# Projection tiles of z, q, o and the gates moved from the projection stage into the steps of the scans

**Trace summary.** The page is one execution under the profiler, slowest core; times in us unless marked ns, Lnnn a source line. Parts: engine busy times, 40 slices in busy tenths (PEclk is TensorE's granted clock), DMA queues, the critical chain, the costliest instruction groups (busy, mean ns, idle before and its releaser), DMA issues. The chain is left out here.

```text
span 1018.4 us, 14660 instructions; the slowest of 8 cores (1009.1 to 1018.4 us)
## 1 busy us (share of the span) xinstructions
PE 871.4 (86%) x5579; PEld 770.7 (76%) x5579; DVE 537.1 (53%) x921; ACT 449.6 (44%) x910; POOL 170.9 (17%) x170
## 2 busy tenths in 40 slices
PE   4599999989999999999988278747479698999997
PEld 2278999978988999988865268636369697898895
DVE  2534457575223334301005176437875857999997
ACT  4343433222134744412112472328564447777674
POOL 0400000000000111110124020204234520111110
PEclk9799999999998999999999587768779999999999
DMA  8832544554545677713228454465145334566670
GB/s 263 266 124 90 171 127 136 164 171 164 171 161 196 178 219 225 218 42 91 85 87 192 126 120 160 125 176 154 46 148 197 123 118 166 206 230 232 223 248 24
DMA packets 69238, 162.02 MB, mean 159 GB/s; under 512 B 6608, under 2 KB 32608, under 8 KB 68528
## 3 DMA queue, kind: packets, MB, share of 16 engines
q1 hardware_dynamic: 63472, 140.17, 45.1%
q0 software_dynamic: 5696, 20.91, 5.3%
HBM read 140.69 MB, written 20.36 MB: 158 GB/s over the span
## 5 line engine op out<-in xcount | busy, mean ns | idle before, releaser
L1024 DVE TENSOR_TENSOR wl<-raw,wh 128x1024 fp32r<-128x1024 f32 x58 | 71.0, 1226 | 186.3 <-ACT wh L904 186.2
L273 PE MATMUL acc<-uh,wh 128*128 128x274 f32 (+3 forms) x616 | 165.2, 323 | 2.5 <-issue 2.5
L273 PE MATMUL acc<-uh,wl 128*128 128x274 f32 (+3 forms) x616 | 162.8, 319 | 0.0
L273 PE MATMUL acc<-ul,wh 128*128 128x274 f32 (+3 forms) x616 | 162.8, 319 | 0.0
L273 PEld LDWEIGHTS acc<-uh,wh 128*128 128x128 f32 x616 | 115.0, 192 | 17.1 <-issue 16.9
L273 PEld LDWEIGHTS acc<-ul,wh 128*128 128x128 f32 x616 | 116.0, 191 | 0.0
L273 PEld LDWEIGHTS acc<-uh,wl 128*128 128x128 f32 x616 | 115.6, 191 | 0.0
L904 ACT ACTIVATE wh<-raw 128x1024 fp32r<-128x1024 f32 x58 | 61.4, 1060 | 113.7 <-DMA raw<-in_w_in_ch 105.8
L2595 PE MATMUL acc_o<-a_hi,wh_o 128*128 128x274 f32 x192 | 59.4, 310 | 13.1 <-DVE a_lo L2621 10.9
L3024 DVE SCALAR_TENSOR_TENSOR y<-gp,par,y 128x128 f32<-128x128 f32 (+1 forms) x176 | 66.9, 389 | 3.4 <-ACT gp L2919 1.4
L2595 PE MATMUL acc_o<-a_lo,wh_o 128*128 128x274 f32 x192 | 57.2, 298 | 0.0
(11 more groups left out here) (415 smaller groups left out, 1900.5 us busy)
## 6 DMA issues: line engine op xcount, KB each, us to landing
raw<-in_w_in_ch SPq DMA_DIRECT2D x53, 512.0 KB, 5.1
raw_u<-in_w_up SPq DMA_DIRECT2D x44, 512.0 KB, 4.5
raw<-in_w_ada SPq DMA_DIRECT2D x38, 512.0 KB, 6.5
raw<-in_w_o SPq DMA_DIRECT2D x24, 512.0 KB, 4.4
raw_d<-in_w_down SPq DMA_DIRECT2D x22, 512.0 KB, 4.5
scr_xbc<-branch POOLq DMA_DIRECT2D x10, 576.0 KB, 8.8
raw<-scr_xbc SPq DMA_DIRECT2D x9, 640.0 KB, 6.7
wa<-in_w_ada SPq DMA_DIRECT2D x10, 512.0 KB, 12.1
```

Of the source, the lines that this page charges most:

```text
L273: ins = pe.matmul(acc[:, bank, 0:n], w, act[:, kt, t0:t0 + n], start=(kt == 0 and s), stop=(last_k and e))
L1024: dve.tensor_tensor(lo, w, hi.bitcast(F32), ALU.subtract).then_inc(lo_done, 1)
```

**Starting point.**

| what | value |
|---|---|
| median of 3 runs | 1020.78 us (1020.65 to 1063.18) |
| profiled execution, span of its slowest core | 1018.4 us |
| spans of the 8 cores | 1009.1 to 1018.4 us |
| TensorE matmul busy | 871.4 us (86%) |
| TensorE weight load busy | 770.7 us (76%) |
| VectorE busy | 537.1 us (53%) |
| ScalarE busy | 449.6 us (44%) |
| GpSimd busy | 170.9 us (17%) |
| DMA | 162.02 MB, mean 159 GB/s |

**Reference program.**

```python
u = rmsnorm(h, norm_mix) * (1.0 + scale1) + shift1
proj = u @ w_in                     # 1024 -> 6720 columns
z, xbc, dt_raw, q, k, v, o, i_raw, f_raw, gates = split(proj)
xbc = silu(dwconv1d(xbc))           # then x, B, C of the SSD branch
y_f, s_f = ssd_chunked(xs, dt[:, :, 0], A[0], Bm, Cm, ssd_s0[:, 0])
y_b, s_b = ssd_chunked(flip(xs), ...)
y = rmsnorm((y_f + flip(y_b) + d * xs) * silu(z), ssd_norm)
h_f, C_f, n_f, m_f = mlstm_chunked(q * DK**-0.5, k, v, ig, fg, ...)
h_b, ... = mlstm_chunked(flip(q), flip(k), flip(v), ...)
hm = rmsnorm(h_f + flip(h_b), ml_norm) * sigmoid(o)
mix = (sigmoid(g_ssd) * (y @ w_o_ssd) + sigmoid(g_ml) * (hm @ w_o_ml)) @ w_out
h = h + gate1 * mix                 # then the ConvFFN sub-layer and a last rmsnorm
# returned: h of context and latent tokens, and the context's final states
# (s, C, n, m), both directions
```

**Patch.** The 36 tiles of 274 columns leave the projection stage. 9 of them are made in the SSD states stage, 13 in the SSD forward pass, 6 in the mLSTM states stage and 8 in the mLSTM forward pass, one to a step: TensorE's 24 matmuls are put in as two halves, ScalarE's eviction and weight copy and VectorE's subtraction beside them. For that the split input (uh, ul) stays in memory over all scans, and the scans' buffers are laid into its columns that no tile reads any more. z, o and the mLSTM gate are kept in memory; only q and the SSD gate are still stored. Silu and sigmoid are applied to whole buffers later. SyncE no longer waits for a final state at the end of a state block; GpSimd does in the block that follows. The scans clamp and exponentiate the loaded lines in place, with no separate buffers. The loads of k, v and the cached state, which SyncE issued during the SSD forward pass, are issued at the start of the mLSTM states stage, and the SSD states stage has one transposition buffer in place of two. The gate steps of the projection stage move from between its last tiles to between the v jobs.

```diff
-TX, TK, TQ, TZ, TO, TG = 1, 13, 17, 21, 29, 37
+TX, TK, NT = 1, 13, 17
 TC = TX + 10
-NT = 53
+MZ, MQ, MO, MS, MG, MT = 0, 8, 12, 20, 28, 36
...
+def mix_load(sp, a, mx, n):
+    if n >= RING:
+        sp.wait_ge(mx["w_hi"], n - RING + 1)
+        sp.wait_ge(mx["w_lo"], n - RING + 1)
+    src = a["w_in_ch"][NT + n] if n < MT else a["w_o"][n - MT]
+    sp.dma_start(mx["raw"][:, n % RING, :, :], src).then_inc(mx["raw_in"][n % RING], 16)
+def mix_high(act, mx, n):
+    act.wait_ge(mx["raw_in"][n % RING], 16 * (n // RING + 1))
+    if n >= MIX_RING:
+        act.wait_ge(mx["done"], n - MIX_RING + 1)
+    act.activation(mx["wh"][:, n % MIX_RING, :, :], mx["raw"][:, n % RING, :, :], ACT.Copy).then_inc(mx["w_hi"], 1)
+def mix_low(dve, mx, n):
+    dve.wait_ge(mx["w_hi"], n + 1)
+    dve.tensor_tensor(mx["wl"][:, n % MIX_RING, :, :], mx["raw"][:, n % RING, :, :],
+                      mx["wh"][:, n % MIX_RING, :, :].bitcast(F32), ALU.subtract).then_inc(mx["w_lo"], 1)
+def mix_product(pe, mx, n, half):
+    if half == 0:
+        pe.wait_ge(mx["w_hi"], n + 1)
+        pe.wait_ge(mx["w_lo"], n + 1)
+        if n >= 2:
+            pe.wait_ge(mx["out"], n - 1)
+    cols = slice(S0, S0 + M)
+    for kt in range(4 * half, 4 * half + 4):
+        wh, wl = mx["wh"][:, n % MIX_RING, kt, :], mx["wl"][:, n % MIX_RING, kt, :]
+        for j, (w, x) in enumerate(((wh, "uh"), (wh, "ul"), (wl, "uh"))):
+            m = pe.matmul(mx["acc"][:, n % 2, 0:M], w, mx[x][:, kt, cols], start=(kt == 0 and j == 0),
+                          stop=(kt == KD - 1 and j == 2))
+    if half:
+        m.then_inc(mx["done"], 1)
...
+def mix_out(act, mx, n):
+    act.wait_ge(mx["done"], n + 1)
+    src = mx["acc"][:, n % 2, 0:M]
+    scale = 1.0
+    if n < MQ:
+        dst = mx["gate"][:, n - MZ, :]
+    elif MO <= n < MS:
+        dst = mx["og"][:, n - MO, :]
+    elif n >= MG:
+        dst = mx["gate"][:, n - MG, :]
+    else:
+        j = mix_spilled(n)
+        if j >= MIX_OUT:
+            act.wait_ge(mx["stored"][j % MIX_OUT], mix_stored(j - MIX_OUT))
+        dst = mx["ob"][:, j % MIX_OUT, :]
+        scale = DK ** -0.5 if n < MO else 1.0
+    act.activation(dst, src, ACT.Copy, scale=scale).then_inc(mx["out"], 1)
...
+def mix_store(sp, scr, mx, n):
+    if not (MQ <= n < MO or MS <= n < MG):
+        return
+    j = mix_spilled(n)
+    src, sem = mx["ob"][:, j % MIX_OUT, :], mx["stored"][j % MIX_OUT]
+    sp.wait_ge(mx["out"], n + 1)
+    if n < MO:
+        sp.dma_start(scr["qk"][j][:, 0:SEL], src[:, 0:SEL]).then_inc(sem, 16)
+        sp.dma_start(scr["qk"][j][:, CTX:Q], src[:, SEL:M]).then_inc(sem, 16)
+    else:
+        sp.dma_start(scr["gate"][:, n - MS, :], src).then_inc(sem, 16)
...
+        f = {"x": [stripe(mx, n) for n in range(NC)],
+             "xdt": [[stripe(mx, 7 + 2 * n + d) for d in range(2)] for n in range(2)],
+             "line": [stripe(mx, 11 + n).rearrange("p (d i) t -> p d i t", d=2) for n in range(LINE_RING)],
+             "xw": stripe(mx, 14), "dful": stripe(mx, 15),
...
-            sp.dma_start(f["z"][:, :, :], scr["z"]).then_inc(f["z_in"], 16)
-            sp.wait_ge(st_used, 2)
-            sp.dma_start(o["ssd"], fin[:, :, :]).then_inc(o["stored"], 16)
-            sp.wait_ge(o["stored"], STORED["ssd"])
+            for n in range(NA):
+                mix_load(sp, a, mx, n + RING)
...
+                if n == 5:
+                    sp.wait_ge(st_used, 2)
+                    sp.dma_start(o["ssd"], fin.rearrange("p (d i) n -> p d i n", d=2)).then_inc(o["stored"], 16)
...
-            turn(0)
-            turn(1)
-            chunk_sum(0)
-            chunk_sum(1)
-            turn(2)
-            chunk_sum(2)
-            turn(3)
-            for j in range(NO):
-                if j + 1 < NO:
-                    turn(NC + j + 1)
-                outer_sum(j)
+            for n in range(NA):
+                turn(n)
+                for half in range(2):
+                    mix_product(pe, mx, n, half)
+                if n == 1:
+                    chunk_sum(0)
+                    chunk_sum(1)
+                if n == 2:
+                    chunk_sum(2)
+                if n >= NC:
+                    outer_sum(n - NC)
...
+                    mix_out(act, mx, n - 1)
+                mix_high(act, mx, n + 1)
+            act.wait_ge(mx["out"], MQ)
+            act.activation(mx["gate"][:, :, :], mx["gate"][:, :, :], ACT.Silu)
...
+                n = tile_at(u)
+                if n is not None:
+                    mix_load(sp, a, mx, n + RING)
+                    mix_store(sp, scr, mx, n - 1)
+                if r == 1 and c + 2 < NC:
...
+            pool.wait_ge(o["stored"], STORED["ssd"])
...
+                    mix_product(pe, mx, tile_at(0), 0)
...
+                n = tile_at(u)
+                if n is not None and u:
+                    mix_product(pe, mx, n, 0)
...
+                if n is not None:
+                    mix_product(pe, mx, n, 1)
...
+                if n is not None:
+                    mix_out(act, mx, n - 1)
+                    mix_high(act, mx, n + 1)
...
+                if tile_at(u) is not None:
+                    mix_low(dve, mx, tile_at(u) + 1)
...
-            sp.dma_start(f["og"][:, :, :], scr["o"]).then_inc(f["og_in"], 16)
-            sp.wait_ge(st_used, 2)
-            sp.dma_start(o["ml"], fin[:, :, :, :]).then_inc(o["stored"], 16)
-            sp.wait_ge(o["stored"], STORED["ml"])
+            for n in range(K_RING):
+                load_k(sp, scr, f, n)
+                load_v_chunk(sp, scr, f, n)
+            for n in range(NC, NC + V_RING):
+                load_v_chunk(sp, scr, f, n)
...
+            for n in range(NA):
+                tile = tile_at(n)
+                if tile is not None:
+                    mix_load(sp, a, mx, tile + RING)
+                    if n:
+                        mix_store(sp, scr, mx, tile - 1)
...
+                tile = tile_at(w)
+                if tile is not None:
+                    mix_product(pe, mx, tile, 0)
...
+            act.activation(gate_ml[:, :, :], gate_ml[:, :, :], ACT.Sigmoid).then_inc(gate_open, 1)
+            act.wait_ge(gate_s_in, 16)
+            act.activation(gate_ssd[:, :, :], gate_ssd[:, :, :], ACT.Sigmoid).then_inc(gate_open, 1)
```

More of the change, by code:

```diff
@@ L179, in build @@
             first["hi"], first["lo"], first["done"] = open_sems(nc, "w_hi_done", "w_lo_done", "tile_done")
-            norm_mix(nc, a, k, cond, uh, ul, raw, raw_in, first, early["u"])
-            project(nc, a, k, g, cond, uh, ul, raw, raw_in, first, scr, o, early)
+            norm_mix(nc, a, k, cond, uh, ul, raw, raw_in, first, early["u"], slab)
+            project(nc, a, k, g, cond, uh, ul, raw, raw_in, first, scr, o, early, mx, slab)
         clear_sems(nc)
-        ahead = {"raw": raw,
-                 "gate": ctx.enter_context(nc.sbuf_tensor("gate_ml", [P, KD, M], F32)),
-                 "raw_in": open_sems(nc, *[f"o_raw{i}" for i in range(O_RING)])}
@@ L187, in build @@
-        ahead["gate_in"], = open_sems(nc, "o_gate_ml")
+        gate = ctx.enter_context(nc.sbuf_tensor("gate_ml", [P, KD, M], F32))
         with ExitStack() as scan:
[L190 to L198, removed]
+            mx["gate"] = gate
+            mx["og"] = scan.enter_context(nc.sbuf_tensor("og", [P, KD, M], F32))
+            mx["acc"] = scan.enter_context(nc.psum_tensor("acc_mx", [P, 2, 512], F32))
+            mx["ob"] = scan.enter_context(nc.sbuf_tensor("out_mx", [P, MIX_OUT, M], F32))
+            ssd(nc, a, k, g, scr, o, branch, early, slab, mx)
+            mlstm(nc, a, k, g, scr, o, branch, slab, mx)
@@ L199, in build @@
+        wide.close()
+        ahead = {"raw": raw, "raw_in": mx["raw_in"], "gate": gate, "stored": mx["stored"]}
         h = ctx.enter_context(nc.sbuf_tensor("h", [P, KD, M], F32))
@@ new lines, in mix_stored @@
+def mix_stored(j):
+    return sum(32 if i < MO - MQ else 16 for i in range(j % MIX_OUT, j + 1, MIX_OUT))
+def mix_store(sp, scr, mx, n):
[9 more added lines that the diff above has]
+        sp.dma_start(scr["gate"][:, n - MS, :], src).then_inc(sem, 16)
@@ L618, in schedule @@
         jobs.append(("w", i))
-        for _ in range(2 if 1 <= i < TQ else 0):
+        for _ in range(2 if i else 0):
             units[i].append(n)
@@ L787, in _ @@
                 load_xc(sp, scr, early, n)
+            sp.wait_ge(rows_done, 1)
+            with nc.allow_non_contiguous_dma(reason="eight single values"):
+                sp.dma_start(o["m"][0:8, :], row["mf"][32:40, CTX - 1:CTX]).then_inc(o["stored"], 16)
+                sp.dma_start(o["m"][8:16, :], row["mb"][40:48, 0:1]).then_inc(o["stored"], 16)
             sp.wait_ge(lines_done, 1)
@@ L795, in _ @@
             sp.dma_start(scr["lines0"][0], picked[:, :]).then_inc(lines_stored, 16)
[L796 to L799, removed]
+            sp.wait_ge(hi_done, NT + VALL)
+            sp.wait_ge(lo_done, NT + VALL)
+            for n in range(RING):
+                mix_load(sp, a, mx, n)
```

(141 more changed lines are left out.)

672 lines of the change are left out of this document (343 added, 329 removed).

**Estimate beforehand.** It took TensorE to bound the projection stage but not the scans, and summed 1021 - 116 - 25 + 15 + 15 + 18 + 12 = 940 us, range 908 to 972 us.

**Outcome.** The edit cost 1.3% of the run time.

The changed kernel took 1034.8 us (median of 4 runs, 1028.8 to 1039.0), 1.0131 times the time of the kernel before [1.0085, 1.0177]: it is slower by 1.3%, where 8% faster was forecast. Medians here are over all runs, while ratios leave disturbed runs out; where the two differ, the ratio is the one to read.

A forecast was written before the change was run, and what follows sets the result against it.

The forecast's parts named there:

- 116 us forecast: Projection stage: 36 tiles leaving it, at 3.23 us a tile, would free 116 us.
- 12 forecast: mLSTM forward pass: held by VectorE, it gets 8 x 1.23 us there and 26 us on TensorE: 12 us more.
- 15 us for the SSD forward pass: SSD forward pass: 13 tiles, 42 us, beside 61 us recorded at a clock of 0.69, would add 15 us.
- 25 us for the waits at the ends of the states blocks: Ends of the state blocks: of two holes, 19.5 and 15.9 us, 25 us saved by moving the wait to GpSimd.
- 16 us of idle against 29 us of matmuls in the SSD states stage: SSD states stage: with 16 us of idle and 29 us of added matmuls, it becomes about 15 us longer.
- +8 us was forecast for both: Both states stages: 15 us more for SSD, 18 us more for mLSTM, less 25 us of saved waits.
- The prediction's case for a slower kernel: Scan steps: every tile's work end to end, 213 us against 116 + 35 saved, about 1083 us; chance 0.02.

**Why the prediction was wrong.**

**The main cause.** 8% faster was forecast, 1.3% slower was measured, because the SSD forward pass went from 68.9 to 140.8 us. The main cause is that the loads of its lines (the rows that ScalarE clamps and exponentiates for each step) came late. SyncE, which works in program order, has to wait for VectorE's subtraction of a tile before it issues the next weight load, and the lines stood behind that load; they then landed some 8 us later, and the next subtraction came only after the clamp of those lines. ScalarE waited 59.1 us for them. With only these line loads issued one step earlier, ahead of the weight load, the kernel took 999.5 us and not 1034.8 (ratios 0.9784 and 1.0131), and the pass 107.9 us. 35 us decide the sign of the change. They do not explain the whole miss of the forecast: without them the kernel is 2.2% faster than before, not 8%.

**What was right.** Taking 36 tiles out of a stage bound by TensorE did free about what was said: 116 us forecast, 108.2 measured up to the first transposition of the states. One part was overlooked: the gate steps that had stood between these tiles now stand between the v jobs, and the stretch from the end of the last projection tile to the SSD states went from 103.3 us (422.8 to 526.1) to 119.7 (298.2 to 417.9), with 513 matmuls in it in place of 432. The mLSTM forward pass grew by 14.6 us (12 forecast, from VectorE's added subtractions). VectorE's busy time there rose by 7.8 us and TensorE's by 22.8; which of them the 14.6 us come from was not tried, so the match may be luck.

**The step that failed: 15 us for the SSD forward pass.** It was priced by engine busy time: 42 us of matmuls against idle time and a better clock. The clock did rise, from 0.70 to 0.81, and 0.88 with the lines first. But TensorE's busy time did not set the length. Leaving out 22 of 24 matmuls of the pass's 13 tiles, an estimated 38 us of TensorE at full clock (286 times the 0.134 us of one in the stage they came from), brought 9 us in the changed kernel, and 5 us, within the noise, once a fourth line buffer had ended the wait for lines. The added 71.9 us divide like this on core 4:

| part of the pass | us | shown by |
|---|---|---|
| late lines | 34.8 | 140.8 to 106.0 with a fourth buffer and lines two steps earlier |
| tiles' matmuls, copies and subtractions | 14.9 | 106.0 to 91.1 with nearly all of them left out |
| the rest | 22.2 | 91.1 against 68.9 |

The parts were taken away in this order; in another order the shares could differ. In the changed kernels the pass, as it is cut here, also takes in the start of the next stage, because the first half of that stage's first tile now stands before its first transposition. In the run with nearly all of the tiles' work left out that stage began at 560.65 us and the transposition came at 563.80:

```profile
560.65 0.14 POOL L2198 MEMSET v_one<- 128x24 f32 x1 [28.39 <-POOLq L355]
...
563.80 1.12 PE L2127 MATMUL trk<-con,ul_room 128*128 128x128 f32 x4
```

In the kernel before the two fall together at 643.5 us. Cut at the start of the next stage, the three parts are 36.8, 13.1 and 19.0 us.

The rest was not isolated. It has the evictions, 13 of 0.4 us, and in it ScalarE still waited 28.5 us for tiles that were two matmuls long. That fits a loss through the order of the streams: the second half of a tile stands behind the `yd` matmuls of its step, which wait for VectorE; the eviction waits for that half, and ScalarE's next weight copy and clamp stand behind the eviction. Three engines that had run some way ahead of each other then go in lock-step.

The same trace shows the coupling in the other direction too. TensorE stood idle for 20.3 us, in five waits, before the first half of a tile, and each wait ended 0.1 us after VectorE's subtraction for that tile, which stands at the end of VectorE's step. The longest:

```profile
498.15 2.67 DVE L1956 TENSOR_TENSOR uh_room<-ul_room,slab 128x512 f32<-128x512 f32 x2 [0.24 <-DVE slab L1947]
...
501.65 1.18 POOL L1413 TENSOR_TENSOR xd<-uh_room,wl_room 128x512 f32<-128x512 f32 x1 [1.97 <-DVEq L1978]
501.66 1.31 DVE L245 TENSOR_TENSOR wl<-raw,wh 128x128 fp32r<-128x128 f32 x1 [0.24 <-DVE uh_room L1972]
...
503.07 0.57 PE L263 MATMUL acc_mx<-uh,wh 128*128 128x274 f32 x1 [7.37 <-issue]
503.43 3.51 PE L1816 MATMUL yd<-ul_room,uh_room 128*128 128x64 f32 x16
...
504.10 0.28 DVE L245 TENSOR_TENSOR wl<-raw,wh 128x128 fp32r<-128x128 f32 x1
```

The `yd` matmuls stand behind that half, though VectorE's products for them (L1956) were ready at 500.82 us, 2.6 us before they began; at the three later waits it was 2.2 to 3.4 us. All this is an argument from the waits: no run put the tile's halves elsewhere in the streams, and other changes of the pass (lines overwritten in place, operands in strided stripes, a later `xdt`) were not tried alone.

**A sum that counted twice: 25 us for the waits at the ends of the states blocks.** From 557.0 to 573.5 us of the kernel before, TensorE and ScalarE did nothing at all:

```profile
557.00:573.50 16.50, 0.00 (x0) 0.00 (x0) 1.48 (x3) 0.00 (x0) 2.48 (x2) 0.59 0.78 207
```

Part of this idle time had already been used to take in the tiles' matmuls (16 us of idle against 29 us of matmuls in the SSD states stage), and then was saved again. SyncE's own waits for the two final states were also shorter than the 25 us, 20.9 us together:

```profile
SPq L1348 <- DMA out_ssd<-fin: 13.0, 1, 13.0
...
SPq L1909 <- DMA out_ml<-fin_c: 7.9, 1, 7.9
```

With the two waits put back into the changed kernel it took 1032.8 us (ratio 1.0100, interval [1.0041, 1.0159]), not more than without them (1.0131, [1.0085, 1.0177]): as the traces show it, the tiles fill the time in which the stores land.

**The states stages.** With this, +8 us was forecast for both, and +28.8 us was measured. The mLSTM states stage (37.5 to 54.7 us) had a DMA share of 0.99 at 260 GB/s, 0.76 at 204 before. The weights of its six tiles now meet there with the k and v loads that had been issued during the SSD pass, and idle time of TensorE helps little while the DMA engines are full. This was read from the traces and not tried by a run.

**The way to a slower kernel was the wrong one.** The prediction's case for a slower kernel had each tile's copy, subtraction, matmuls and eviction end to end in the steps (about 1083 us). The slower time that was measured came from a load queued behind an unrelated wait, which no duration in the rows before shows.

**What to carry to other kernels.**

Before work is put between the steps of a latency-bound pass, draw for each engine, SyncE too, what each of its instructions waits for in program order, and look for a load that a near step needs behind a wait on the new work: here it closed a loop of 13 to 18 us a turn. Issue the near loads first: that alone gave 35 us. One more buffer and a further step of lead ended the wait for them, but brought only 4 us, within the noise, because other waits took its place. Idle time of an engine in such a pass is not a place for work until it is known what ends it, and an idle stretch can be filled or saved, but only once in a sum.

**What the runs showed of the hardware.**

- The line loads took a median of 5.2 us from issue to landing before (at most 14.5 us) and 6.6 us after (at most 12.3 us), though the DMA share of the pass was lower (0.39 before, 0.30 after); six of the 16 loads of the changed kernel were issued in the stage before the pass. Their target had changed from one contiguous buffer to stripes of a wider one, and packets under 2 KB rose from 32608 to 53776 on the slowest core's page, for 155.05 MB and not 162.02 MB. That the packets made them slower was not tried.
- The granted clock followed the work and not the time: in the pass it was 0.70 before, 0.81 after, 0.91 with the fourth buffer, and 0.67 with nearly all of the tiles' work left out as well. Just after a 4.93 us wait, at 536 us, the 274-column matmuls of the changed kernel started 0.23 us apart, at a granted clock of 0.50 (the 1.2 GHz level). At 542 us, after TensorE had worked almost without a gap, they started 0.13 us apart, at 1.00 (2.4 GHz). So the same tile half cost almost twice as much after a wait:

```profile
536.00:538.80 2.80, 2.71 (x12) 2.74 (x13) 0.59 (x1) 0.00 (x0) 0.00 (x0) 0.50 0.56 164
542.10:543.80 1.70, 1.70 (x16) 1.65 (x14) 0.00 (x0) 0.00 (x0) 0.00 (x0) 1.00 0.37 45
```

  The Trainium skill, "TensorE: Matmul & The Clock Gate", Part 1, says that the default state is the throttled one, 1.2 GHz in place of 2.4, and that activity releases it; the trace agrees, by 0.23 against 0.13 us.
- Leaving work out slows what stays. With 286 matmuls left out of the kernel with the fourth line buffer, TensorE's busy time in the pass fell by 21.7 us (86.4 to 64.7) and not by the 38 us they would take at full clock, as the granted clock fell from 0.91 to 0.66. Such a run understates what the matmuls cost.
- One eighth of a subtraction on VectorE took 0.28 us alone, and 1.31 us each of the four times that it began 0.01 us after a 1.18 us multiplication on GpSimd (501.65 us in the lines above is one of them). With the full work, the subtractions took 1.42 us on average in the changed kernel and 1.23 in the one before; that this has the same cause was not tried.
